# Six expert-weight loads of a transformer layer, issued in halves

**Profiler page.** The page is one execution under the profiler, slowest core; times in us unless marked ns, Lnnn a source line. Parts: engine busy times, 40 slices in busy tenths (PEclk is TensorE's granted clock), DMA queues, the critical chain, the costliest instruction groups (busy, mean ns, idle before and its releaser), DMA issues.

```text
span 460.8 us, 8805 instructions
## 1 busy us (share of the span) xinstructions
PE 442.4 (96%) x3565; PEld 344.9 (75%) x3565; DVE 270.4 (59%) x526; ACT 187.1 (41%) x355; POOL 35.9 (8%) x36
## 2 busy tenths in 40 slices
PE   8999999999999999999999999999997999998984
PEld 7999899899999999998876647565663665674532
DVE  3759667999999987867468272613536523322023
ACT  6654557546655456654465023131220231220114
POOL 1010000222122331410010000000000000000000
PEclk9999999999999999999999999999998999999999
DMA  8992546868735366797797899999999999999992
GB/s 273 295 295 95 183 150 206 297 240 310 263 127 191 115 227 228 279 350 232 274 343 297 299 425 421 421 420 417 422 420 422 419 421 420 420 420 422 415 334 95
DMA packets 56571, 141.74 MB, mean 308 GB/s; under 512 B 8683, under 2 KB 40658, under 8 KB 44754
## 3 DMA queue, kind: packets, MB, share of 16 engines
q1 hardware_dynamic: 56242, 141.10, 81.0%
q10 hardware_dynamic: 288, 0.07, 0.1%
HBM read 140.11 MB, written 1.05 MB: 306 GB/s over the span
## 4 chain that ended last, share of the span: by engine, by line
PE 59%; SPq 20%; DVE 8%; DMA 6%; ACT 3%; issue 2%; POOL 1%; ACTq 0%; DVEq 0%
SPq L552 17%; PE bank L1703 10%; PE bank L1705 9%; PE bank L1704 9%; PE bank L2068 8%; DMA part_words<-in_w_exp_down 4%; PE bank L2112 4%; SPq L647 2%; DVE w_parts L1059 2%; DVE scratch L1085 2%; PE bank L1934 2%; PE bank L1936 2%; PE bank L1935 2%; PE bank L1680 1%; DMA expert_slots<-in_w_in 1%
## 5 line engine op out<-in xcount | busy, mean ns | idle before, releaser
L1703 PE MATMUL bank<-act_hi,w_parts 128*128 128x256 f32 x384 | 110.0, 286 | 0.7 <-DVE w_parts L1059 0.5
L1705 PE MATMUL bank<-act_lo,w_parts 128*128 128x256 f32 x384 | 107.8, 281 | 0.0
L1704 PE MATMUL bank<-act_hi,w_parts 128*128 128x256 f32 x384 | 107.7, 281 | 0.0
L1059 DVE TENSOR_TENSOR w_parts<-expert_slots,w_parts 128x1024 fp32r<-128x1024 f32 (+4 forms) x63 | 81.7, 1324 | 17.8 <-ACT w_parts L738 17.7
L2068 PE MATMUL bank<-expert_slots,merged_t 128*64 128x256 f32 (+1 forms) x608 | 78.8, 380 | 0.9 <-ACT merged_t L929 0.4
L1703 PEld LDWEIGHTS bank<-act_hi,w_parts 128*128 128x128 f32 x384 | 72.7, 189 | 2.9 <-issue 1.6
L1704 PEld LDWEIGHTS bank<-act_hi,w_parts 128*128 128x128 f32 x384 | 72.4, 188 | 0.1
L1705 PEld LDWEIGHTS bank<-act_lo,w_parts 128*128 128x128 f32 x384 | 72.4, 189 | 0.0
L738 ACT ACTIVATE w_parts<-expert_slots 128x1024 fp32r<-128x1024 f32 (+4 forms) x63 | 62.0, 1021 | 25.3 <-issue 13.2
L2068 PEld LDWEIGHTS bank<-expert_slots,merged_t 128*64 128x64 f32 (+1 forms) x608 | 46.1, 124 | 20.2 <-issue 3.1
L2068 PE MATMUL bank<-scratch,merged_t 128*32 128x256 f32 (+1 forms) x224 | 50.0, 380 | 0.0
(11 more groups left out here) (324 smaller groups left out, 761.1 us busy)
## 6 DMA issues: line engine op xcount, KB each, us to landing
expert_slots<-in_w_exp_down SPq DMA_DIRECT2D x20, 1024.0 KB, 15.4
expert_slots<-in_w_exp_gate SPq DMA_DIRECT2D x19, 1024.0 KB, 10.5
expert_slots<-in_w_exp_up SPq DMA_DIRECT2D x19, 1024.0 KB, 12.3
expert_slots<-in_w_gate SPq DMA_DIRECT2D x16, 1024.0 KB, 6.3
expert_slots<-in_w_in SPq DMA_DIRECT2D x7, 1024.0 KB, 5.7
scratch<-in_w_exp_gate SPq DMA_DIRECT2D x7, 1024.0 KB, 23.7
scratch<-in_w_exp_up SPq DMA_DIRECT2D x7, 1024.0 KB, 26.0
part_words<-in_w_exp_gate SPq DMA_DIRECT2D x6, 1024.0 KB, 15.3
```

The costliest lines, as they stand in the source:

```text
L1059: ins = V.tensor_tensor(part_slice(WL, q, where), raw, f32(part_slice(WH, q, where)), ALU.subtract)
L1703: mm(dst, wh, xh, start=first, stop=False)
L1704: mm(dst, wl, xh, start=False, stop=False)
L1705: return mm(dst, wh, xl, start=False, stop=last)
```

**Starting point.**

| | value |
|---|---|
| median of 3 runs | 462.83 us |
| the profiled execution's own time, and its span | 462.67 us, 460.8 us |
| PE, PEld, DVE, ACT busy share | 96%, 75%, 59%, 41% |
| mean HBM rate over the span | 306 GB/s |
| chain that ended last | PE 59%, SyncE's queue 20%, DVE 8%, DMA 6% |
| SyncE's issues at L552 in that chain | 17% |
| granted TensorE clock | 0.995 |

**Computes.**

```python
# xb: the tokens of one expert; w1, w3: 1024 x 256, w2: 256 x 1024
def ffn(args):
    xb, e = args
    return (jax.nn.silu(xb @ w1[e]) * (xb @ w3[e])) @ w2[e]

out = lax.map(ffn, (rows.reshape(n_blk, MOE_ROW_BLOCK, d), blk_e)).reshape(p_rows, d)
y = out[dest] * sw[:, None]
return jax.ops.segment_sum(y, st, num_segments=t)
```

**Modification.** The loads 20, 22 (slots 0, 2), 21, 23 (slots 1, 3) and 24, 26 (slots 4, 6) are each made as two DMAs of 512 KB. The first half of each (columns 0 to 1023 of the slot, which stripes 0 to 3 have read) waits for a new signal after stripe 3 of the product; the second half waits for the product's end, as the whole load did. The semaphores' target counts allow for the added transfers, and two pairs of other semaphores are merged into one to make room for the new one. The register reads of the two experts of loads 24 and 26 stand ahead of both loads.

```diff
+        IN_HALVES = (20, 21, 22, 23, 24, 26)
+
         def landed(i):
-            return 16 * (i // RING + 1)
+            return 16 * (i // RING + 1) + 16 * len([h for h in IN_HALVES if h % RING == i % RING and h <= i])
...
-            static = FIRST_SORTED - RING
-            for i in ISSUE[:static]:
-                freed(i)
-                load_expert(i, LOADS[i][0])
+            def load_halves(loads, products, experts):
+                for half in range(2):
+                    c = slice(half * D, half * D + D)
+                    sp.wait_ge(*((s.hid_ps if products % 2 == 0 else s.gate_ps, products // 2 + products % 2) if half else
+                                 (s.half_ps, products)))
+                    for i, e in zip(loads, experts):
+                        sp.dma_start(ring_slot(i % RING)[:, c], (e_gate, e_up, e_down)[LOADS[i][1]][e][:, c]).then_inc(exp_in[i % RING], 16)
+
+            for products, loads in enumerate(((20, 22), (21, 23))):
+                load_halves(loads, products + 1, [LOADS[i][0] for i in loads])
             sp.wait_ge(s.order_ready, 1)
-            expert = {}
-            for i in ISSUE[static:]:
+            expert = {position: sp.value_load(LIST[0:1, position:position + 1], min_val=0, max_val=NE - 1)
+                      for position in (LOADS[24][0], LOADS[26][0])}
+            load_halves((24, 26), 3, [expert[LOADS[i][0]] for i in (24, 26)])
+            for i in ISSUE:
+                if i in IN_HALVES:
+                    continue
...
                             ins = mm(hidden_bank(n, pair)[at:at + width, up * FF:(up + 1) * FF], x, w,
                                      start=(k == 0), stop=(k == KD - 1), skip_group_check=True)
+                        if n == 0 and (pair == 0 or not up) and k == KD // 2 - 1:
+                            ins.then_inc(s.half_ps, 1)
                     ins.then_inc(signal, 1)
```

More of the change, by code:

```diff
@@ L157, in trunk_kernel @@
             tile_done h_ready wr_ready h_sq h_root h_rstd hs_hi hs_split hst_ps hst_sb_act dve_copies logits_ps router_exp router_tables
-            rank_ps total_ps counts_sb sel_ready gather_ps xe_ready key_ready columns_ps places_ready rows_ps order_ready over_ready
+            rank_ps total_ps counts_sb sel_ready gather_ps xe_ready key_ready half_ps order_ps places_ready order_ready over_ready
             wselt_ps selt_sb hid_ps gate_ps hid_t hid_ready hidt_ps hidt_sb y_ps y_hi y_split o_ps
@@ L481, in trunk_kernel @@
         ISSUE = sorted(range(RING, LAST), key=given_back)
+        IN_HALVES = (20, 21, 22, 23, 24, 26)
         def landed(i):
-            return 16 * (i // RING + 1)
+            return 16 * (i // RING + 1) + 16 * len([h for h in IN_HALVES if h % RING == i % RING and h <= i])
         def ring_loads(r):
-            return len(range(r, len(LOADS), RING))
+            return landed(max(range(r, LAST, RING))) // 16
         def wide(pair, k):
@@ L1429, in order_places @@
             def order_places():
-                dve.wait_ge(s.columns_ps, 1)
+                dve.wait_ge(s.order_ps, 1)
                 olink(V.tensor_copy(COLS[some, :], STEP_Y[some, 64:66]))
@@ L1441, in order_rows @@
                 dve.wait_ge(s.places_ready, 2)
-                dve.wait_ge(s.rows_ps, 1)
+                dve.wait_ge(s.order_ps, 2)
                 olink(V.tensor_copy(POS, STEP_Y[:, 128:128 + NE]))
@@ L2037, in order_columns @@
                 mm(STEP_Y[0:NE, 65:66], tab("iota", slice(0, 1))[:, 0:NE], ones_mat[0:1, 0:1], start=True, stop=True)\
-                    .then_inc(s.columns_ps, 1)
+                    .then_inc(s.order_ps, 1)
             def order_lists():
@@ L2043, in order_lists @@
                 mm(STEP_Y[0:1, 96:96 + NE], COLUMNS[0:NE, 1:2], PLACES[0:NE, 1, :], start=True, stop=True)
-                mm(STEP_Y[:, 128:128 + NE], ones_mat[0:NE, :], PLACES[0:NE, 2, :], start=True, stop=True).then_inc(s.rows_ps, 1)
+                mm(STEP_Y[:, 128:128 + NE], ones_mat[0:NE, :], PLACES[0:NE, 2, :], start=True, stop=True).then_inc(s.order_ps, 1)
             def hidden(n, pair, awake=None):
```

**Effect.** New time over old: 1.0015, so close to no change.

The changed kernel takes 463.33 us (median of 16 runs, 462.63 to 464.45), the kernel before 462.68 us in runs beside it (16 runs, 462.00 to 463.34). The ratio is 1.0015, with a 95% interval of 1.0009 to 1.0022: slower by 0.65 us.

The account below looks back on a forecast made before the run. The prediction took expert weight transfers to bound the kernel from about 256 to 445 us: a 2.1 us earlier start less about 0.4 us dry leaves 1.7 us, 462.8 - 1.7 = 461.1 us; it predicted 461.2 us, between 460.6 and 462.5 us.

Parts of the forecast that it names:

- 1.7 us of gain: Whole kernel: the transfer stream starts about 2.1 us earlier, loses about 0.4 us running dry, and 1.7 us is left.
- the stretch is bound by the transfers: From about 256 to 445 us, expert weight transfers set the pace: DMA share near 1.0 at about 420 GB/s.
- the first halves leave some 2 us sooner than the second ones: First product: 1 MB leaves at about 252.2 us, the other 1 MB at 254.3 us, starting the stream 2.1 us earlier.
- the first place where the gain would be given back: Down load issued at 284.33 us, called the tightest place: a stream 2.1 us ahead runs dry there for about 0.4 us.
- Step one that failed: Down load issued at 284.33 us: lands after 6.4 us against 4.7 us into an empty queue, so 1.7 us queued ahead.
- the prediction's limit: At the load issued at 284.33 us: only 1.7 us of work queued ahead, so a larger lead runs dry.
- Step two: At the load issued at 284.33 us: a stream 2.1 us ahead runs dry for about 0.4 us, the only loss counted.
- Step three: Loads behind 294 us: more than 1.7 us of work queued ahead, and from 327 us on the queue itself is full.
- The term for the halves: Halved loads: twice as many issues cost SyncE about 0.35 us each, in time when it waits anyway; nothing added.
- The way to slower that was named: Six halved loads at 354 instead of 420 GB/s: 2.8 us lost against 2.1 gained, 463.5 us; slower by over 0.2%: 0.07.

**Why the prediction was wrong.**

**The main cause.** The first loads left 2.1 us sooner, 1.7 us of gain was forecast, and the kernel became 0.65 us slower, because the transfers gave the start back where they had to wait for PE. The kernel's end follows the slowest of the 16 DMA engines' shares (by 10.2 us in all eight traces), and the supply of loads behind 284 us is set by PE, which gives the slots back just in time and which the change does not speed up. The early start put the transfers 0.69 MB (1.7 us at 420 GB/s) ahead by 256 us; 0.33 MB of that was gone by 284 us, after the half loads; and from 284 to 320 us, where freed slots came just in time, the DMA engines ran partly dry and 0.8 MB (1.9 us) more was lost, where the prediction had 0.4 us. That it is the releases is shown by two pairs of kernels with and without an early start of the first two loads, in halves. With PE as it was, the transfers were 0.72 MB ahead of the kernel before at 284 us and 0.21 MB behind it at 325 us, and the time was 0.1% above its base (462.96 against 462.71 us). With products left out on PE, so that the slots came back 2 us sooner, they were 0.58 MB ahead at 284 us and 0.57 MB at 325 us, and the time was 460.72 against 462.56 us.

**What held.** That the stretch is bound by the transfers, and that the first halves leave some 2 us sooner than the second ones (252.62 against 254.70 us), proved right. So did the first place where the gain would be given back: the load issued at 284.3 us. Taking work off PE alone moved nothing (462.56 us), so the bandwidth did set the end before.

**Step one that failed: one tight place, the load issued at 284.33 us, with 1.7 us of work queued ahead of it.** The 1.7 us were read from landing times, 6.4 us against 4.7 us for a load into an empty queue. A landing is that of the slowest share. The first share of the load into the empty queue came 4.39 us after its issue (258.73 us), that of the load in question 4.89 us after (289.22 us): by the same measure the fastest engine had 0.5 us queued, not 1.7. (It may have been somewhat more, since the first packets into the empty queue took 0.9 us instead of 0.31, which is in the 4.39.) So engines ran dry before the prediction's limit. With the transfers 0.3 to 1.1 us ahead, and the slot back 0.36 us later in that trace, the rate fell to 336 GB/s from 284 to 288 us.

**Step two: the dry time was taken as the only loss (0.4 us).** The rate was also low behind the gap: 366 GB/s from 288 to 291 us, against 423. The slowest share went from 0.3 us ahead to 0.9 us behind within one load. Why an engine that still had work slowed down too was not settled, but in these traces it goes with the late release: with the first two loads early, the last share came 3.94 us after that of the load before it, and 2.48 us after it, which is the time of one load, once PE gave the slot back sooner.

**Step three: "Loads behind 294 us show more than that queued".** By their landings they did, by their first shares hardly. The load issued at 294.09 us had its first share after 5.08 us, 0.7 us more than into the empty queue, and the one issued at 314.56 us after 4.47 us, 0.1 us more: that one, and not the one at 284.33 us, was the tightest of all. The rate fell at 296 to 299 us (358 against 426 GB/s) and at 316 to 320 us (408 against 426). When the two loads at 284 us were made early as well, their patch was filled and the loss at 316 to 320 us grew (348 GB/s): 462.51 us, level with before.

**The term for the halves, taken as nothing.** In its sum the prediction gave SyncE's issues and the smaller packets no price. With the same halves issued only at the products' ends the kernel took 464.48 us, 1.5 us more than before by the ratio of the runs: four issues do the work of two, and the engines were at a share of 0.74 from 256 to 260 us. What of this is the issues and what the smaller packets was not separated. In the changed kernel, where the halves are spread out in time, the trace shows a loss of 0.33 MB, or 0.8 us, from 256 to 284 us. The way to slower that was named (halved loads at a lower rate, outweighing the start) was in part this, but by itself it did not outweigh the start; it took the dry places behind 284 us.

**What stays open.** By the traces' sums the net is about 0.4 MB, 1 us, of which 0.36 us is the later beginning of that execution; the medians say 0.65 us. How far the final spread of the shares, 3.0 to 5.4 us over the kernels, is chance, was not tried. Nor was why packets are slow behind a gap.

**What to carry to other kernels.**

An earlier transfer is worth only as much as the tightest of the later releases has queued ahead of it; walk through all of them before adding up the gain, and count for the fastest DMA engine, not for the landing (here the slowest engine lost time too as soon as others ran dry). Where loads and compute are both just in time, shift both or neither: the first pair's early start was worth nothing alone and 1.8 us once PE gave slots back 2 us sooner. Half loads are not free where the queue is empty: six loads in halves that started no earlier cost 1.5 us.

**What the runs showed of the hardware.**

- The 16 shares of a load drift apart and come together only little while all engines are busy: 0.3 us at 259 us, 1.5 us at 288 us, 4.1 us at 450 us in the kernel before. In the saturated stretch this goes in steps: from load to load the spread stays the same to some 0.04 us, and it grew from 1.17 to 1.51 us and from 1.49 to 1.80 us where an instruction fetch fell in between (one packet of 16 KB on one engine, which began at 274.99 and 293.05 us and took 1.0 and 1.1 us). That the fetches are the cause was not tried. The end of the kernel followed the last share by 10.2 us in all eight traces.
- A packet of 8 KB took 309 to 314 ns in the settled stretches and one of 4 KB 159 ns: 1 to 3% more for each byte.
- The first packets into an empty queue were slow: those of 8 KB that began between 255 and 256 us in the kernel before took 873 ns (median), and 309 ns in the microsecond after.
- Behind a place where the engines ran dry, packets were slow too: those of 8 KB that began between 288 and 290 us took 369 ns in the mean in the changed kernel and 313 ns in the kernel before.
- The transfers ran at 420 GB/s from 325 to 400 us. The Trainium skill, "DMA: Bandwidth & Descriptors", section "Specifications", gives about 358 GB/s as the limit of HBM for one core, as half of what two cores share, and 435 GB/s as the ceiling of the fabric; here one core alone lies above the first and 3% below the second.
